# Norm roots applied behind the products in a two-block model kernel

## The edit

For the norms ahead of the input projection, of the NSA half of the first output projection, of the MLP and of the expert queries, the activations are now multiplied by the gain alone, as they are split: ScalarE makes the high part with the gain as its scale, VectorE the low part in one instruction per tile. The factor (the reciprocal root) is put to the results of the products, by tokens: to u, gate, q, k, v and the gates, to the NSA half's product before it is added to the other half's, to each pair of hidden units, to the queries and to each pair of expert products. Gate and query evictions move from ScalarE to VectorE for it. The squares of the input, of the second block's input and of the query norm are added up by GpSimd, with one sum on TensorE; those of the NSA half are summed behind the first group of products, those of the MLP between the products of its first group.

For the norms behind the projections, of the second block's input and of the output, the gain is multiplied in by ScalarE beside the products, so that behind the root VectorE multiplies by the factor alone. The input comes in four pieces, by turns with the first weights, where the first weights waited for all pieces. The first weights of the queries are taken in another order, second half of the features first. The diff is cut to its core.

```diff
-        g_gate_in = pairs_of(A["w_in"], 8, 8, "act")
+        g_gate_in = pairs_of(A["w_in"], 8, 8, "dve")
...
-        g_q = pairs_of(A["w_in"], 16, 8, "act")
+        g_q = pairs_of(A["w_in"], 16, 8, "dve")
...
-        g_wq = pairs_of(A["wq2"], 0, KT, "dve")
+        g_wq = pairs_of(A["wq2"], 0, KT, "dve", halves=[1, 0])
...
-        SUMS_AT = (17, 26, 35, 36)
+        ADDED_FROM = (0, 16, 32, 40, 48, 56)
+        SUMS_AT = (1, 10, 19, 20, 21, 22)
...
-            def gemm_wide(g, x, x_at=None, besides=()):
+            def gemm_wide(g, x, x_at=None, besides=(), squares=False):
...
                             made = mm(o[:, 0:SEQ], lo[:, k - k0, :], x[:, k, 0, :], False, k == k_end - 1)
-                        made.then_inc(unit_done, 1)
+                            if k == k0 + 7:
+                                made.then_inc(unit_done, 1)
+                            if squares and j == 0 and k % 2:
+                                sums(1, k == 1, k == KT - 1)
...
-            t.wait_ge(params_in, 32)
-            sums(8)
...
+                if i == 0:
+                    t.wait_ge(params_in, 16)
+                    sums_of_added(0)
...
-            t.wait_ge(attn_y, NH)
-            sums(4)
+            for i, g in enumerate(g_out1):
+                gemm(g, x2, AT_NSA if i == 0 else None)
+                if i == 0:
+                    t.wait_ge(attn_y, NH)
+                    sums(4)
...
-            for i, g in enumerate(g_out1):
-                gemm(g, x2, AT_LRU if i == 0 else None)
-            sums_of_added(0)
+            sums_of_added(1)
...
-            sums(8)
...
-                    gemm_wide(g, x2, AT_MLP if c == 0 and i == 0 else None)
+                    gemm_wide(g, x2, AT_MLP if c == 0 and i == 0 else None, squares=c == 0 and i == 0)
...
-                gemm(g, x2, AT_S5 - 4 if i == 0 else None, beside)
+                gemm(g, x2, AT_S5 if i == 0 else None, beside)
...
-            sums_of_added(2)
...
-            def scaled_split(src, dst, gain, n, at=0, gain_at=0, keep=None):
+            def low_gained(src, dst, i, gain, gain_at):
+                p = pairs_out[0]
+                pairs_out[0] += 1
+                v.wait_ge(ah_made, p + 1)
+                for j in range(2):
+                    made = v.scalar_tensor_tensor(out=dst[:, i + j, 1, :], in0=src[:, j, :], scalar=col(gain, gain_at + j),
+                                                  in1=dst[:, i + j, 0, :].bitcast(F32), op0=ALU.mult, op1=ALU.subtract)
+                made.then_inc(*up(al_made))
+            def times_rstd(o, x, r=rstd[:, :]):
+                v.wait_ge(*mine.now)
+                return v.tensor_tensor(o, x, per_token(r), ALU.mult)
+            def scaled_split(src, dst, gain, n, r):
...
-                def scaled(i):
-                    return xs[:, (first + i // 2) % 2, :] if keep is None else flat(keep[:, i:i + 2, :])
...
+                    x = xs[:, (first + i // 2) % 2, :]
...
-                            made = v.scalar_tensor_tensor(out=scaled(i)[:, j * SEQ:(j + 1) * SEQ], in0=src[:, i + j, :],
-                                                          scalar=col(gain, gain_at + i + j), in1=rstd[:, :],
-                                                          op0=ALU.mult, op1=ALU.mult)
+                            made = v.scalar_tensor_tensor(out=x[:, j * SEQ:(j + 1) * SEQ], in0=src[:, i + j, :],
+                                                          scalar=col(gain, i + j), in1=r, op0=ALU.mult, op1=ALU.mult)
...
-                        low_part(scaled(i - 2), dst, at + i - 2)
-            def add_normed(delta, gain):
-                v.wait_ge(*mine.now)
+                        low_part(xs[:, (first + i // 2 - 1) % 2, :], dst, i - 2)
+            def add_normed(delta):
...
-                    for j in range(2):
-                        made = v.scalar_tensor_tensor(out=d[:, j, :], in0=d[:, j, :], scalar=col(gain, i + j),
-                                                      in1=rstd[:, :], op0=ALU.mult, op1=ALU.mult)
-                    made.then_inc(*up())
+                    times_rstd(d, d).then_inc(*up())
...
-            for g in g_kv:
+                v.wait_ge(*end_of(g))
+                times_rstd(gate_in[:, 2 * i:2 * i + 2, :], two(whole(g))).then_inc(*up(gemm_dve))
+                if i == 0:
+                    v.wait_ge(small_turned, 1)
+                    v.tensor_copy(rstd_tok, psum[:, 7, SEQ:SEQ + 2 * P:P]).then_inc(*up())
+            for i, g in enumerate(g_kv):
...
+                v.wait_ge(*end_of(g))
+                if i >= 2:
+                    v.wait_ge(*evicted(g_kv[i - 2]))
+                times_rstd(two(xs[:, i % 2, :]), two(whole(g))).then_inc(*up(xs_made))
...
+                        if g and i == 1:
+                            split_heads(g - 1)
...
+                split_heads(NKV - 1)
...
-            root(4, MW)
-            scaled_split(y[:, 8:16, :], x2, "gnorm_nsa", 8, 8)
...
-                o = flat(projected_pair(2 * i))
+                o, x = flat(projected_pair(2 * i)), xs[:, i % 2, :]
...
+                if i == 0:
+                    root(4, MW)
...
+                times_rstd(two(x), two(whole(g))).then_inc(*up())
...
-                v.tensor_tensor(o, o, whole(g), ALU.add).then_inc(*up(gemm_dve))
+                v.wait_ge(*mine.now)
+                v.tensor_tensor(o, o, x, ALU.add).then_inc(*up(gemm_dve))
...
-            for _ in add_normed(projected_pair, "norm_mix_post"):
-                pass
-            root(8, D)
-            scaled_split(h, x2, "norm_mlp_pre", KT)
+            def split_pair(i):
+                low_gained(h[:, i:i + 2, :], x2, i, "norm_mlp_pre", i)
+            for i in add_normed(projected_pair):
+                if i:
+                    split_pair(i - 2)
+            split_pair(KT - 2)
...
+                times_rstd(two(x), two(x)).then_inc(*up())
...
-            root(8, D)
-            scaled_split(h, x2, "norm1", KT, keep=x_whole)
+            root(1, D)
+            for i in range(0, KT + 2, 2):
+                if i < KT:
+                    x = x_whole[:, i:i + 2, :]
+                    times_rstd(x, x).then_inc(*up(xs_made))
+                if i:
+                    low_part(flat(x_whole[:, i - 2:i, :]), x2, i - 2)
...
+            def split_result(i):
+                low_gained(h[:, 2 * i:2 * i + 2, :], x2, 2 * i, "norm2", 2 * i)
...
+                if i > 4:
+                    split_result(i - 1)
...
-            root(1, D)
-            scaled_split(h, x2, "norm2", KT)
+            for i in (7, 0, 1, 2, 3):
+                split_result(i)
...
-                v.tensor_copy(flat(q2[:, 2 * i:2 * i + 2, :]), whole(g)).then_inc(*up(gemm_dve))
+                times_rstd(q2[:, 2 * i:2 * i + 2, :], two(whole(g))).then_inc(*up(gemm_dve))
...
-                add_halves(two(gelu_slot[:, i % U_SLOTS, :]), g)
+                o = two(gelu_slot[:, i % U_SLOTS, :])
+                v.wait_ge(half_out, g.half + 1)
+                v.wait_ge(*mine.now)
+                v.tensor_tensor(o, products(g, 0), two(half[:, g.half % 2, :]), ALU.add).then_inc(*up())
+                times_rstd(o, o).then_inc(*up(gemm_dve))
...
+                if i == 0:
+                    root(1, D)
...
-            v.wait_ge(*mine.now)
-            for i in range(KT):
-                made = v.scalar_tensor_tensor(out=h[:, i, :], in0=h[:, i, :], scalar=col("final", i), in1=rstd[:, :],
-                                              op0=ALU.mult, op1=ALU.mult)
-                if i % 4 == 3:
+            for i in range(0, KT, 2):
+                made = times_rstd(h[:, i:i + 2, :], h[:, i:i + 2, :])
+                if i % 4 == 2:
...
-            def root():
+            def root(r=rstd[:, :]):
...
-                a.activation(rstd[:, :], rstd[:, :], ACT.Sqrt).then_inc(*up(root_made))
+                a.activation(r, r, ACT.Sqrt).then_inc(*up(root_made))
...
+            def high_gained(src, dst, i, gain, gain_at):
+                pairs_out[0] += 1
+                for j in range(2):
+                    made = a.activation(dst[:, i + j, 0, :], src[:, j, :], ACT.Copy, scale=col(gain, gain_at + j))
+                made.then_inc(*up(ah_made))
+            def gained(dst, src, gain, i):
+                a.wait_ge(*mine.now)
+                for j in range(2):
+                    made = a.activation(dst[:, j, :], src[:, j, :], ACT.Copy, scale=col(gain, i + j))
+                made.then_inc(*up())
...
-            a.dma_start(cols[:, :], A["cols"]).then_inc(params_in, 16)
-            a.dma_start(const[:, :], A["consts"]).then_inc(params_in, 16)
+            a.dma_start(cols[:, :], A["cols"]).then_inc(x_in[0], 16)
...
-            a.wait_ge(params_in, 32)
+            a.dma_start(const[:, :], A["consts"]).then_inc(params_in, 16)
+            a.wait_ge(table_made, 1)
+            a.activation(sq[:, 1, 0:1], sq[:, 0, 0:1], ACT.Square).then_inc(*up())
...
-                a.wait_ge(x_in[i // 4], 16)
```

(141 more changed lines are left out.)

75 lines of the change are left out of this document (44 added, 31 removed).

## The computation

```python
def rms_norm(x, g):
    y = x * lax.rsqrt(jnp.mean(x * x, axis=-1, keepdims=True) + 1e-6)
    return y * g

def first_block(...):
    z = rms_norm(h, norm_mix_pre) @ w_in
    ...                                   # u, g_lru, q, k and v of three branches, gates
    y = jnp.concatenate([rms_norm(y_lru, gnorm_lru), rms_norm(y_nsa, gnorm_nsa)], axis=-1)
    h = h + rms_norm(y @ w_out, norm_mix_post)
    f = jnp.square(jax.nn.relu(rms_norm(h, norm_mlp_pre) @ mlp_w1)) @ mlp_w2
    h = h + rms_norm(f, norm_mlp_post)
    return h + jax.nn.sigmoid(h @ ple_gate) * (p @ ple_proj)

def second_block(...):
    z = rmsnorm(h, norm1_g) @ w_in
    ...                                   # mLSTM heads hm, S5 groups ys
    h = h + jnp.concatenate([hm, ys], axis=-1) @ w_out
    h = h + peer(rmsnorm(h, norm2_g), peer_wq, peer_subkeys, peer_u, peer_v)
    return rmsnorm(h, final_g)
```

## The kernel as it stood

| what | before |
|---|---|
| median time, three runs (lowest to highest) | 3496.49 us (3493.54 to 3497.51) |
| profiled execution: its time, its span | 3502.59 us, 3500.8 us |
| granted TensorE clock, mean | 0.978 |
| TensorE matmul busy | 3351.7 us (96%) |
| VectorE busy | 2260.2 us (65%) |
| ScalarE busy | 1575.3 us (45%) |
| GpSimd busy | 249.0 us (7%) |
| moved by DMA | 653.37 MB, mean 187 GB/s |
| TensorE's waits for a low part of activations (L1076), the page's largest releaser | 38.8 us, 16 times |

### Profiler output for the unedited kernel

One profiled execution on the slowest core, in us unless ns is written; L12 is line 12 of the kernel. 1 busy time (PEld: TensorE's weight loads), 2 busy tenths in 40 slices (PEclk: granted clock), 3 DMA queues, 4 the chain that ended last, 5 costly groups with the idle time before them and its releaser, 6 DMA issues.

```text
span 3500.8 us, 50655 instructions
## 1 busy us (share of the span) xinstructions
PE 3351.7 (96%) x20740; PEld 2971.4 (85%) x20740; DVE 2260.2 (65%) x3099; ACT 1575.3 (45%) x2047; POOL 249.0 (7%) x153
## 2 busy tenths in 40 slices
PE   7998979999999988999888999999999999999998
PEld 7997768888888888888778988888888888888887
DVE  4654557654565456799446789877545566666665
ACT  3554436664444444222443444444445444444443
POOL 0000110000000002466000000000000000000001
PEclk9998999999999999999999999999999999999999
DMA  5553125666555554554334566666677777767664
GB/s 178 165 177 111 61 97 184 222 217 205 187 186 187 187 155 142 173 170 162 118 103 144 170 207 204 205 228 229 220 234 250 235 235 236 236 235 233 229 204 145
DMA packets 216432, 653.37 MB, mean 187 GB/s; under 512 B 37446, under 2 KB 56551, under 8 KB 214119
## 3 DMA queue, kind: packets, MB, share of 16 engines
q1 hardware_dynamic: 199736, 629.02, 55.1%
q10 hardware_dynamic: 16464, 21.11, 1.7%
HBM read 605.80 MB, written 44.24 MB: 186 GB/s over the span
## 4 chain that ended last, share of the span: by engine, by line
PE 82%; DVE 11%; ACT 3%; issue 1%; DMA 1%; ACTq 0%; POOL 0%; SPq 0%; POOLq 0%; DVEq 0%
PE psum L499 82%; DVE w_lo L1054 3%; ACT w_hi L1920 1%; ACT mixers L2098 1%; DVE mixers L1540 1%; DVE xs L1540 1%; DVE mixers L1422 1%; DVE xs L1090 1%; DVE x L1076 1%; DVE xs L1422 0%; DVE rstd L1070 0%; DMA raw<-in_w_in 0%; DMA raw<-in_w_v 0%; DVE routing L1782 0%; PE psum L503 0%
## 5 line engine op out<-in xcount | busy, mean ns | idle before, releaser
L499 PE MATMUL psum<-x,w_hi 128*128 128x512 f32 (+1 forms) x7744 | 2149.3, 349 | 74.0 <-DVE x L1076 37.4
L1054 DVE TENSOR_TENSOR w_lo<-raw,w_hi 128x1024 fp32r<-128x1024 f32 x1010 | 1258.6, 1247 | 1015.5 <-ACT w_hi L1920 1013.8
L1920 ACT ACTIVATE w_hi<-raw 128x1024 fp32r<-128x1024 f32 x1010 | 1067.9, 1058 | 1440.0 <-PE psum L499 1324.8
L499 PE MATMUL psum<-x,w_lo 128*128 128x256 f32 (+1 forms) x5920 | 1677.1, 283 | 0.0
L499 PEld LDWEIGHTS psum<-x,w_hi 128*128 128x128 f32 x7744 | 1361.0, 193 | 281.6 <-issue 50.8
L499 PEld LDWEIGHTS psum<-x,w_lo 128*128 128x128 f32 (+1 forms) x5920 | 1136.1, 192 | 0.4
L499 PE MATMUL psum<-expert_hidden,w_hi 128*128 128x512 f32 x1024 | 361.9, 397 | 0.0
L499 PE MATMUL psum<-mlp_hidden,w_hi 128*128 128x512 f32 x1024 | 361.9, 397 | 0.0
L499 PE MATMUL psum<-mlp_hidden,w_lo 128*128 128x256 f32 x1024 | 288.2, 281 | 0.0
L499 PE MATMUL psum<-expert_hidden,w_lo 128*128 128x256 f32 x1024 | 288.2, 281 | 0.0
L499 PEld LDWEIGHTS psum<-mlp_hidden,w_hi 128*128 128x128 f32 x1024 | 192.2, 188 | 47.6
(11 more groups left out here) (307 smaller groups left out, 2238.8 us busy)
## 6 DMA issues: line engine op xcount, KB each, us to landing
raw<-in_mlp_w SPq DMA_DIRECT2D x256, 512.0 KB, 3.6
raw<-in_peer_u SPq DMA_DIRECT2D x256, 512.0 KB, 4.1
raw<-in_peer_v SPq DMA_DIRECT2D x256, 512.0 KB, 4.0
raw<-in_w_in SPq DMA_DIRECT2D x128, 512.0 KB, 4.2
raw<-in_w_out SPq DMA_DIRECT2D x64, 512.0 KB, 3.6
raw<-in_ple_gate SPq DMA_DIRECT2D x32, 512.0 KB, 4.0
raw<-in_wq SPq DMA_DIRECT2D x32, 512.0 KB, 3.7
scratch_gelu<-expert_gelu SPq DMA_DIRECT2D x64, 256.0 KB, 2.2
```

What stands on the lines that cost most here:

```text
L499: return t.matmul(o, l, r, start=start, stop=stop)
L1054: v.tensor_tensor(lo, raw[:, m % SLOTS, 0:units[m][1]], hi.bitcast(F32), ALU.subtract).then_inc(*up(lo_made))
L1920: a.activation(halves_of(m)[0], raw[:, m % SLOTS, 0:units[m][1]], ACT.Copy).then_inc(*up(hi_made))
```

## Forecast, written ahead of the run

The prediction took the kernel as bound by TensorE almost everywhere, busy for 96% of the span. Its terms, 16 + 4 + 10 + 4 + 13 + 2 - 6 = 43 us off 3496.5, gave about 3453 us, range 3437 to 3471.

## Timing with the edit

Run time stayed within half a per cent, down by 0.35%.

The changed kernel takes 3482.89 us (median of four runs, 3478.89 to 3490.45) against 3497.0 us for the kernel before on the same chip (3493.54 to 3501.72). The ratio is 0.9965, with a 95% interval from 0.9954 to 0.9977: 12 us faster by the ratio, 14 by the medians, where the forecast was 43. It lies outside the range.

What follows compares the result with a forecast made beforehand.

Steps and rivals of the forecast that it cites:

- charged 6 as a cost: Added VectorE work: 5 us in the routing and the stretch before it, 1 us for evictions moved to VectorE.
- 16 us to go: At the start: products begin on unscaled pieces near 11 us instead of 25, taking 16 us off.
- one sum after VectorE's and GpSimd's adding remains: At the start: only this sum is left of the squares, whose own matmuls took 9.7 us; part of 16 us off.
- 7 us were to go: Before the second half of the first output projection: 6.5 of 12 us are idle, and 7 us go.
- attention to give back 3: In attention: the splitting now sits inside it and gives back about 3 us.
- 10 us were to go: Before the MLP: 15.4 of 39 us idle; the second pass overlaps with the residual adds, loses its root: 10 us off.
- 4 us were to go: Ahead of the second block's norm: 7.7 us of sums shrink to one, the last pair still comes first: 4 us off.
- ahead of the queries 13: Ahead of the queries: 27 us hold 98 matmuls at clock 0.75, needing 13 at full clock, so 13 us go.
- 5 us were charged: In the routing, VectorE already busy 66.2 of 70 us, and the nearly full stretch before it: 5 us lost.
- 1 us was charged: For evictions moved to VectorE: 1 us lost.
- The forecast's own way to the other side: VectorE limits routing and attention, 64 expert pairs and extra splits cost 0.7 us each, start held up: about 3505 us; slower 0.02.

## Afterwards

### Why the prediction was wrong

The main cause: the change does take the holes ahead of the norms away, but what replaces the scaling stands in VectorE's and ScalarE's orders in front of the next weights' splits, and there TensorE loses much of it again. In the profiled executions, whose weight units serve as marks, the change gave 12.2 us instead of 43, so 30.8 are missing. Of these, 8.5 are missing in the first output projection, 5.0 beside keys and values and 3.5 in the routing, 17.0 in the three places where this happens; 9.5 at the start and 3.9 ahead of the MLP are most of the rest. Leaving the factor out for keys and values and for the expert products, and moving the gain of the output projection behind the next high parts, brought the kernel from 3482.9 to 3463.8 us; by the marks the three places gave 19.8. Of these 19 us the forecast had charged 6 as a cost. The result needs both factors; only the move of the gain keeps all work.

- **At the start the products were to begin near 11 us instead of 25, and 16 us to go.** They began at 10.9 us, and the low part of the third weight unit was 17.8 us ahead. Only 6.5 us were left at the eighth. The step that failed is "one sum after VectorE's and GpSimd's adding remains", as if it came in time: TensorE stood 9.3 us for it. Its squares waited on ScalarE behind a weight unit that landed at 27.3 us, and GpSimd then added one by one. With seven small loads issued later the sum began 3 us sooner, bound by GpSimd's seven additions (12.3 us from the first to the end of the last).
- **Before the second half of the first output projection 7 us were to go, and attention to give back 3.** This step failed most, next to the start: 8.5 us. The hole went, and attention gave back 1.6 us, yet from the end of attention to the end of this projection the time rose by 1.5 us, where 7 should have gone. The forecast put the new steps behind each group of products at nothing and did not look at what follows what. Low parts of two units (2.37 us), factor (0.70), addition (0.70), square (0.64), gain (0.91) and first high part (0.96), with short gaps, close a loop, from one group's low parts to the next's, of 6.54 us, while the products of a group need 5.76 at full clock. With the gain moved behind the high parts the loop took 5.85 us, TensorE no longer waited between the later groups, and this stretch took 77.1 us instead of 81.9 (80.4 before the change). The kernel then took 3478.8 us. The first turn is longer still: the root stands in it (0.44, 0.43 and 1.76 us), it takes 8.08 us, and TensorE then waits for 3.3 us. No run took the root out of this turn.
- **Before the MLP 10 us were to go, with the second scaling pass overlapped and its root off the path.** The marks give 6.1, though the first product of the MLP does begin 9.9 us earlier (516.7 us instead of 526.7), and 13.9 us behind the last product of the projection instead of 26.0. A part of that is lost behind it: from the first product to the low part of unit 112 it is 35.2 us instead of 27.1. TensorE is idle there for 2.0 us in the changed kernel and 1.6 before, so neither the second root nor VectorE's splits hold it up much; it has more to do. The 32 matmuls that sum the squares now stand between the first group's products, 9.48 us, where they used to run beside the residual adds, while TensorE had nothing else to do. The forecast put them at nothing. The trace shows where they stand; no run isolates what they cost.

```profile
516.71:551.94 35.23, 33.22 (x160) 27.21 (x161) 29.94 (x60) 23.37 (x39) 0.00 (x0) 0.93 0.30 97
516.71:551.94 35.23, 9.48 (x32) 6.40 (x32) 0.00 (x0) 4.29 (x7) 0.00 (x0) 0.93 0.30 97
```

The rows are the changed kernel's: all instructions, then those on the squares alone; the first two numbers behind the length are TensorE's busy time and matmuls.

- **Ahead of the second block's norm 4 us were to go, ahead of the queries 13.** Measured 3.8 and 12.5. Counting what matmuls need at full clock and taking the rest of the window as the gain was sound for the queries, though 27 us less 13 are 14 and not 13.
- **In the routing 5 us were charged for VectorE's factor on the expert products.** The mechanism was right and the size was low: 8.5 us. Without the factor on the expert products the stretch took 236.4 us instead of 246.1. VectorE was taken as nearly full for 70 us and the stretch before it; over the 80 units of the routing it was busy for 214.7 of 237.6 us, and in these the factor adds 13.0 us at 0.69 us for each instruction. With the whole query part undone the kernel took 3484.2 us against 3482.9: 11.6 us lost ahead of the queries, 9.8 gained in the routing. That part is worth next to nothing.
- **For the results that VectorE now takes instead of ScalarE 1 us was charged.** This was the step most wrong in proportion: 6.0 us in the stretch of keys and values. What VectorE added is one multiply of 0.70 us per pair, but ScalarE's four copies (2.5 us) and the next high part wait for it. TensorE's waits for VectorE there, for low parts and for the recurrence, rose from 3.2 to 7.5 us. With that multiply left out they were 3.2 us again, and the stretch took 96.2 us instead of 101.7. The evictions that moved to VectorE, which the term was meant for, were left in place.

The forecast's own way to the other side, VectorE as the limit through routing and attention, came true in small: 8.5 us in the routing and 1.6 in attention, and not all 64 pairs of expert products at 0.7 us.

The Trainium skill, on the page "PSUM — Partial Sum Buffer", section "Engine vs sequencer instructions", says that the queues of ScalarE, VectorE and GpSimd are strict FIFO. The loop of 6.54 us agrees: the first high part of the next group starts 0.01 us after the gain ahead of it ends (467.83 + 0.49, then 468.33), and moving the gain behind it, with all work kept, shortened the turn to 5.85 us.

The 1.9 us more around the gates and the compression and the 1.6 us more in attention were not isolated.

### What to carry to other kernels

Moving a scale from behind a wait to the results costs an instruction at every result. Price it where the results are taken: write down the closed order of steps from one group to the next on the engines that also prepare the next group, and compare its length with what the products of a group need at full clock. If the loop is longer, reorder first (what nobody waits for goes last), and where the engine is already full, as in the routing here, count every instruction over the whole stretch and not only its fullest part.

### What the runs showed of the hardware

- The multiply by the factor, 128x512 in float32 with a repeated operand, takes 0.69 us, and so does an addition of two full operands of this size in the same loop; so the repeated operand costs nothing extra. The Trainium skill, page "VectorE: DVE Perf Modes", section "The TRN2 errata — SBUF-src ops pay a fixed extra latency per instruction", gives 691 ns for a float32 addition of 512 elements; the trace agrees.
- GpSimd's addition of 128x512 takes 1.27 to 1.30 us at best, and up to 2.16 us in the seven of the start. The seven, which add up eight squares, took 12.3 us from the first to the end of the last with the small loads issued later.
- TensorE's granted clock can stay at the lower of its two levels, 1.2 GHz, while the engine is busy. In three of the seven profiles of the changed kernel and its edits it fell for 34 us in one piece around the compression products; there a window of 38 us shows TensorE busy for 36.55 us at a mean of 0.62, and in the 13 us ahead of it, 255 to 268 us, the engine had been busy for 12.49 us at 1.00. In the others, and in the kernel before, the low piece there was 10 us long. The stretch took 62.9 to 64.1 us instead of 54.3 to 55.9, a cost of 7 to 10 us, more than most effects studied here, so a stage's length was read from its own marks and not from the whole time.
- At a granted clock of 1.00 and TensorE busy throughout, as many matmuls of the same stage (1615) took 285 us in one profile and 280 us in another: the kernel before, and then the one without the factor on keys and values.

```profile
2495.00:2780.00 285.00, 285.00 (x1615) 247.22 (x1614) 152.32 (x144) 137.49 (x161) 0.00 (x0) 1.00 0.72 234
```

```profile
2485.00:2765.00 280.00, 280.00 (x1615) 247.05 (x1614) 170.32 (x172) 141.10 (x161) 0.00 (x0) 1.00 0.73 240
```

The changed kernel, and the one with the small loads issued later, go at the slower pace too: from unit 592 to the end these three take 1243.1 to 1243.3 us, and the other five profiles 1236.0 to 1237.4. So up to 7 us of a difference in whole time between the changed kernel and its edits need not come from the edit. No run explains them.
